# Expert weights in 1 MB pieces with single picks for the first two experts, and eight modulation slots moved to the second layer's attention

## What was changed

Every expert matrix is loaded as two halves of 1 MB with a semaphore of its own for the second (`w_second`). The order for an expert is first halves of gate and up, second halves of gate and up, then down in two. `gate_up` waits for the second halves in front of its ninth matmul, `down` in front of its fifth. PE signals half-way through `gate_up` and `down` (`gu_half`, `down_half`), and SP issues the first half of expert i at the half signal of expert i-3, the second at the whole one.

```diff
+            def part(l, i, m, half, before, e=None):
...
+                slot = 3 * (i % DEEP) + m
+                to, sem = wE[i % DEEP][:, m, 2048 * half:2048 * (half + 1)], (w_second if half else w_ready)[slot]
                 if m < 2:
-                    sp.dma_start(to, src.rearrange("a (p k) n -> (a p) (k n)", k=KC)).then_inc(sem, 16)
+                    src = src.rearrange("a (p k) n -> (a p) k n", k=KC)[:, 4 * half:4 * half + 4, :]
+                    sp.dma_start(to.rearrange("p (k n) -> p k n", k=4), src).then_inc(sem, 16)
...
+            PARTS = ((0, 0), (1, 0), (0, 1), (1, 1), (2, 0), (2, 1))
...
-                    for m in range(3):
-                        part(l, i, m, at("gu_main" if m < 2 else "down_main", l, i + (1 - DEEP)), e)
+                    for m, half in PARTS:
+                        left = ("gu" if m < 2 else "down") + ("_main" if half else "_half")
+                        part(l, i, m, half, at(left, l, i + (1 - DEEP)), e)
```

```diff
-                pick_pair(1)
+                pick_one(0)
+                turn_one(0)
...
+                def pick_one(e):
+                    if e == 0:
+                        pe.wait_ge(*at("one_hot_main", l, 1))
+                    for t in range(NT):
+                        for g in range(2):
+                            mm = pe.matmul(PS[CAP * g:CAP * (g + 1), 0, :], hotp[:, t, CAP * e:CAP * (e + 1)],
+                                           hperm[:, t, 512 * g:512 * (g + 1)], start=(t == 0), stop=(t == NT - 1))
+                    mm.then_inc(S("pick_one"), 1)
+                def turn_one(e):
...
+                    pe.wait_ge(*at("row_one", l, e + 1))
+                    for c in range(4):
+                        tr = pe.transpose(PS[:, 6, P * c:P * (c + 1)], ys[:, e, P * c:P * (c + 1)], ident)
+                    tr.then_inc(S("turned_one"), 1)
...
                 for e in range(E):
...
+                    if e == E - 1:
+                        down(0, e - 1, e)
                     gate_up(0, e, e + 1)
                     if e == 0:
                         index_pair(1)
+                        pick_one(1)
...
-                    if e:
+                    if 0 < e < E - 1:
                         down(0, e - 1, e)
                     if e == 1:
                         turn_pair(1)
                     turn_h(0, e + 1)
+                    if e == 0:
+                        turn_one(1)
```

For the last expert PE does `down` of expert 14 ahead of `gate_up` of 15, and ScalarE copies in that order. The check for further rounds is left out for the last two experts. VectorE does `places` and `rows` behind expert 1 instead of expert 0:

```diff
                 expert(0)
+                expert(1)
                 places(l)
                 rows(l)
-                for e in range(1, E):
+                for e in range(2, E):
```

```diff
-        MOD_WITHIN = {i: slot for i, slot in zip(range(0, 26, 2), [(0, j) for j in range(7, 12)] + [(1, j) for j in range(8)])}
-        MOD_BY_WO, MOD_BY_LOGITS, MOD_BY_RANKS = [(1, 8), (1, 9)], [(1, 10)], [(1, 11)]
+        MOD_WITHIN = ({i: slot for i, slot in zip(range(0, 26, 3), [(0, j) for j in range(7, 12)] + [(1, 0), (1, 1)])},
+                      {i: (1, j) for i, j in zip(range(1, 24, 3), range(4, 12))})
+        MOD_BY_LOGITS, MOD_BY_RANKS = [(1, 2)], [(1, 3)]
...
-            for j in range(10):
+            for j in range(2):
                 add("mod", 1, j)
...
+            for kind, l, j, s in (("wo", 0, 0, 2), ("wo", 0, 1, 5), ("mod", 1, 2, 3), ("mod", 1, 3, 4)):
+                add(kind, l, j, s)
...
-        jobs_b = [("qkv", 1, j) for j in range(6)] + [("wo", 1, j) for j in range(2)]
+        jobs_b = ([("qkv", 1, j) for j in range(6)] + [("mod", 1, j) for j in range(4, 10)] +
+                  [("wo", 1, j) for j in range(2)] + [("mod", 1, j) for j in (10, 11)])
```

More of the change, by code:

```diff
@@ L231, in hybrid_step_kernel @@
         place = {}
-        for kind, l, j, s, _u in jobs:
+        for kind, l, j, s in jobs:
             place[(kind, l, j)] = (s, uses[s])
@@ L245, in hybrid_step_kernel @@
         w_ready = [S(f"w_ready{s}") for s in range(3 * DEEP)]
+        w_second = [S(f"w_second{s}") for s in range(3 * DEEP)]
         def last_use(kind, l, j):
@@ L310, in _ @@
             sp.dma_start(cf[:], t_["consts"]).then_inc(S("ld_const"), 16)
-            for n, (kind, l, j, _s, _u) in enumerate(jobs):
+            for n, (kind, l, j, _s) in enumerate(jobs):
                 if n == 4:
@@ L733, in gate_up @@
                                            start=(k == 0), stop=(k == KC - 1))
+                        if k == 3 and not b:
+                            mm.then_inc(S("gu_half"), 1)
                     mm.then_inc(tile_sem(f"gu_{tag(b)}", l), 1)
@@ L742, in down @@
                 def down(b, e, nth):
-                    weights(2, e)
+                    weights(2, 0, e)
                     pe.wait_ge(*at(f"hT_{tag(b)}", l, nth))
@@ L748, in down @@
                     for f in range(4):
+                        if f == 2:
+                            weights(2, 1, e)
                         for g in range(2):
@@ L752, in down @@
                                            w[:, 1024 * f + 512 * g:1024 * f + 512 * (g + 1)], start=(f == 0), stop=(f == 3))
+                        if f == 1 and not b:
+                            mm.then_inc(S("down_half"), 1)
                     mm.then_inc(tile_sem(f"down_{tag(b)}", l), 1)
-                pick_pair(1)
+                pick_one(0)
+                turn_one(0)
                 pe.wait_ge(*at("nx_ready", l, 1))
@@ L803, in _ @@
                 o_transposes(l)
-                if l == 0:
-                    for slot in MOD_BY_WO:
-                        mod_slot(*slot)
                 project(l, "wo", 2, oT, oT_ready(l), lambda t, l=l: logits(l, t))
@@ L1227, in expert, with further @@
                 def expert(e):
+                    if e < E - 2:
+                        further(e)
+                    main(e)
+                def further(e):
                     nx = dve.value_load(nxi[0:1, e:e + 1], min_val=0, max_val=5)
@@ L1523, in expert @@
                 def expert(e):
-                    further(e)
-                    silu(0, e + 1)
+                    if e < E - 2:
+                        further(e)
+                    if e < E - 1:
+                        silu(0, e + 1)
                     if e > 2:
@@ L1567, in _ @@
                 oT_odd(l)
-                if l == 0:
-                    for slot in MOD_BY_WO:
-                        take_mod(*slot)
                 route(l)
```

138 lines of the change are left out of this document (81 added, 57 removed).

## The computation

```python
for l in range(DEPTH):
    mp = modulation(c_ctx[None, :], w_mod[l], b_mod[l])   # six vectors: shift, scale, gate twice
    ms = modulation(c, w_mod[l], b_mod[l])
    h = modulate(rms_norm(x, g_attn[l]), m[0], m[1])
    x = x + m[2] * (attention(h) @ w_o)
    h = modulate(rms_norm(x, g_ffn[l]), m[3], m[4])
    x = x + m[5] * grouped_moe(h, w_router, ...)          # two of 16 experts for each token
...
def modulation(cvec, w, b):
    m = jax.nn.silu(cvec) @ w + b                         # 1024 x 6144 for each layer
# an expert: (silu(t @ w_gate[e]) * (t @ w_up[e])) @ w_down[e], three matrices of 2 MB
```

## Where the time went without the edit

| What | Before |
|---|---|
| Median of three runs | 1144.63 us |
| The profiled execution's own time | 1143.27 us |
| Its span, first to last instruction | 1141.5 us |
| Mean granted TensorE clock | 0.920 |
| PE busy | 940.8 us, 82% |
| VectorE (DVE), ScalarE (ACT), GpSimd (POOL) busy | 352.2, 211.6, 64.1 us |
| HBM read, mean rate | 306.27 MB, 285 GB/s |
| Chain that ended last | PE 61%, DMA 21%, DVE 8%, ACT 3% |

### Profiler output for the unedited kernel

One profiled execution on the slowest core, in us unless ns is written; L12 is line 12 of the kernel. 1 busy time (PEld: TensorE's weight loads), 2 busy tenths in 40 slices (PEclk: granted clock), 3 DMA queues, 4 the chain that ended last, 5 costly groups with the idle time before them and its releaser, 6 DMA issues.

```text
span 1141.5 us, 13744 instructions
## 1 busy us (share of the span) xinstructions
PE 940.8 (82%) x5348; PEld 469.8 (41%) x5348; DVE 352.2 (31%) x880; ACT 211.6 (19%) x554; POOL 64.1 (6%) x94
## 2 busy tenths in 40 slices
PE   1599899998799899897199998778958998989850
PEld 1344777746433333332044445454453333323210
DVE  1205544234622111110512023882564111211105
ACT  2202444111000000000220003771110000000012
POOL 2100010100100000000200000001000000000020
PEclk9899999997899999999589999789959999999975
DMA  9792999955899999999734034003376999999942
GB/s 281 269 355 74 340 397 386 402 205 212 352 386 427 420 421 420 422 410 403 277 145 139 1 133 174 25 1 129 120 297 235 395 422 420 423 425 409 418 146 106
DMA packets 81988, 325.91 MB, mean 286 GB/s; under 512 B 5660, under 2 KB 5932, under 8 KB 73708
## 3 DMA queue, kind: packets, MB, share of 16 engines
q1 hardware_dynamic: 65440, 280.90, 62.7%
q0 software_dynamic: 10704, 34.40, 8.4%
q10 hardware_dynamic: 5760, 9.44, 2.2%
HBM read 306.27 MB, written 18.55 MB: 285 GB/s over the span
## 4 chain that ended last, share of the span: by engine, by line
PE 61%; DMA 21%; DVE 8%; ACT 3%; issue 2%; SPq 2%; POOL 1%; ACTq 0%; DVEq 0%; POOLq 0%
PE PS L536 24%; PE PS L730 14%; DMA ring<-in_w_up_dram 10%; PE PS L750 7%; DMA work<-in_w_up_dram 5%; PE PS L616 3%; PE PS L514 3%; PE PS L583 2%; DMA modsb<-h_scratch,idxi 2%; PE PS L598 2%; DMA ring<-in_w_mod_dram 2%; PE PS L683 1%; SPq L272 1%; DMA work<-y_scratch,rti 1%; PE PS L660 1%
## 5 line engine op out<-in xcount | busy, mean ns | idle before, releaser
L536 PE MATMUL PS<-ring,work 128*128 128x512 f32 x624 | 277.7, 607 | 10.1 <-ACT work L1368 10.1
L536 PEld LDWEIGHTS PS<-ring,work 128*128 128x128 f32 x624 | 121.2, 195 | 162.0 <-issue 162.0
L730 PE MATMUL PS<-ring,gate_bc 128*64 128x512 f32 x704 | 159.2, 605 | 17.7 <-DMA ring<-in_w_up_dram 13.4
L1213 DVE TENSOR_TENSOR gate_bc<-gate_bc,PS 128x256 f32<-128x256 f32 x36 | 15.2, 421 | 285.2 <-ACT gate_bc L1496 283.8
L730 PEld LDWEIGHTS PS<-ring,gate_bc 128*64 128x64 f32 x704 | 53.5, 139 | 108.1 <-issue 104.7
L750 PE MATMUL PS<-ring,work 128*64 128x512 f32 x384 | 87.2, 595 | 2.3 <-issue 1.1
L514 PE MATMUL PS<-ring,cs 128*32 128x128 f32 x1536 | 50.7, 286 | 32.9 <-DMA ring<-in_w_mod_dram 29.3
L730 PE MATMUL PS<-work,gate_bc 128*64 128x512 f32 x320 | 75.2, 625 | 0.0
L1496 ACT ACTIVATE gate_bc<-PS 128x256 f32<-128x256 f32 x36 | 13.8, 384 | 316.0 <-PE PS L730 316.0
L514 PEld LDWEIGHTS PS<-ring,cs 128*32 128x32 f32 x1536 | 43.3, 115 | 38.3 <-DMA ring<-in_w_mod_dram 30.2
L616 PE MATMUL PS<-work,gate_bc 128*128 128x64 f32 (+1 forms) x336 | 49.4, 290 | 1.0 <-DVE work L978 0.5
(11 more groups left out here) (219 smaller groups left out, 824.6 us busy)
## 6 DMA issues: line engine op xcount, KB each, us to landing
ring<-in_w_mod_dram SPq DMA_DIRECT2D x24, 2048.0 KB, 20.8
ring<-in_w_gate_dram SPq DMA_DIRECT2D x22, 2048.0 KB, 19.9
ring<-in_w_down_dram SPq DMA_DIRECT2D x22, 2048.0 KB, 17.9
ring<-in_w_up_dram SPq DMA_DIRECT2D x22, 2048.0 KB, 24.4
work<-in_w_gate_dram SPq DMA_DIRECT2D x10, 2048.0 KB, 15.7
work<-in_w_up_dram SPq DMA_DIRECT2D x10, 2048.0 KB, 20.9
work<-in_w_down_dram SPq DMA_DIRECT2D x10, 2048.0 KB, 17.6
ring<-in_w_qkv_b_dram SPq DMA_DIRECT2D x6, 2048.0 KB, 22.1
```

The lines of the kernel that those rows point to most:

```text
L536: mm = pe.matmul(PS[:, 2 * t, :], lhs[:, k, P * t:P * (t + 1)], ring[:, s, 512 * k:512 * (k + 1)], start=(k == 0), stop=(k == KC - 1))
L730: mm = pe.matmul(PS[64 * g:64 * g + 64, 4 * b + 1, :], xTx[:, k, :] if b else xTp[:, k, CAP * (e % 2):CAP * (e % 2 + 1)], w[:, 0:2, 512 * ...
L1213: dve.tensor_tensor(hE[:, b, :], sg[:, b, :], PS[:, 4 * b + 1, 256:512], ALU.mult).then_inc(tile_sem(f"h_{tag(b)}", l), 1)
```

## On the chip

New time over old: 0.9845, so faster.

The changed kernel takes 1125.12 us (median of four runs, 1124.10 to 1127.02) against 1143.97 for the kernel before: ratio 0.9845, 95% interval 0.9818 to 0.9871. Forecast were 1131 and a range of 1116 to 1140. The profiled execution has a span of 1122.9 us instead of 1141.5, 18.6 less.

| Point of the trace | Before | After | Shift so far |
|---|---|---|---|
| Output projection of layer 0 starts | 219.23 | 202.34 | -16.9 |
| First gate/up, layer 0 | 299.72 | 280.54 | -19.2 |
| Down of expert 3 landed, layer 0 | 331.60 | 312.48 | -19.1 |
| Last weights of layer 0 landed | 527.48 | 512.08 | -15.4 |
| Last down of layer 0 ends | 538.75 | 515.73 | -23.0 |

What follows compares the result with a forecast made beforehand. Bounds: DMA engines in the expert stage, PE in layer 0's attention, VectorE in layer 1's. Terms -16.7 + 13 - 2 - 3 - 3.5 - 6.5 + 5 = -13.7 gave a median of 1131 us, range 1116 to 1140.

Steps and rivals of the forecast that it cites:

- Part 1: Layer 0: eight modulation slots leave, six from attention and two ahead of the output projection; -16.7 us.
- Part 2: Layer 1's attention: the same eight slots delay VectorE's row maxima, or run at half clock behind sub-norm pauses; +13 us.
- rival A: Layer 1's attention keeps its clock, so part 2 costs 5 us and the tails' half clock goes: 1121; chance 0.18.
- Part 3: Expert-stage fronts: picking the first experts singly starts the first gate/up sooner; -2 us in layer 0, -3 in layer 1.
- Part 4: Expert-stage tails: last expert's pieces are used as they land; -6.5 us in layer 1, -3.5 in layer 0.
- Part 5: Expert loads: gate and up rows shrink from 16 KB to 8 KB, giving more packets; +2.5 us per layer.
- D: Expert loads: the halves' rows move in 2 KB packets, 18 us per layer instead of 2.5: 1162; chance 0.06.
- rival E: Expert loads: each piece pays a start-up, one us for each of 72 further loads: 1203; chance 0.01.
- B: Fronts and tails give nothing, as handovers and half waits cost what they save: 1141; chance 0.09.
- C: Layer 1's attention falls to half clock for its whole length; part 2 is 46 us instead of 13: 1164; chance 0.06.

Runs made afterwards that it cites:

- the slots alone: The kernel before with only the eight modulation slots moved from layer 0 to layer 1's attention: 1138.22 us, ratio 0.9946 to the kernel before.
- pair pick: The changed kernel with the first two experts picked together, as in the kernel before: 1118.97 us, ratio 0.9768 to the kernel before.
- halves unused: The changed kernel with 1 MB pieces, but waits for whole matrices and the old order at the end: 1140.85 us, ratio 0.9972 to the kernel before.

## Review

### Why the prediction came out

Its mechanisms were right but for one. The time, 6 us off, came out in part by luck, since errors cancelled: against the profiled span -13.7 was forecast and -18.6 came; parts 2, 4 and 5 came out 3.3, 3.9 and 1.3 us better than forecast, part 3 came out 3.5 worse.

- **Part 1**, -16.7: measured -16.9. The step times of the earlier trace rows hold unchanged.
- **Part 2**, +13: measured +9.7 (attention 1 grew from 72.1 to 81.8), and 9.0 with the slots alone. The mechanism, VectorE's late row maxima, is in the rows. By their distances the narrow steps with three slots grew by 1.8 (1.0 was forecast: 0.5, twice 1.6, less 2.7), and the slots behind steps 10 and 16 cost 1.4 and 1.8 (1.6 each). Mis-sized were the half-clock slots, put at 3.6 each behind the pauses: behind step 13 the row maximum came 2.0 later (5.73 - 3.75, in a step that was slow before), but the next step took 2.32 where it had taken 3.21, so 1.1 is left; behind step 22 it was 2.4. The slot behind step 19 hid partly in the next pause (0.5). The narrow steps did keep full clock, as the 2.7 assumed (1.00 from 686 to 701 us, 0.65 over the same steps before); behind the pauses rival A did not come true.
- **Part 3**, -2 and -3: the step that failed. First gate/up came when forecast (6.97 and 7.41 us behind the pick against 6.7 and 7.5), but it was not what the queue lacked. The prediction itself worked out that the first down would come later, and still took a gain, in layer 1 because "every early load has landed". There the first down starts 1.8 us later, and expert 3's down landed 39.1 us behind the pick before and after. In layer 0 it landed 38.9 behind the pick where it was 40.4, but 37.3 with the pair pick and all else as changed, and 41.2 with single picks and halves unused: the halves earned that. The runs put single picks at a loss of 2.5 and 2.1 us in the traces, 5 to 9 in the times.
- **Part 4**, -6.5 and -3.5: 7.6 in each tail, of which layer 0's store and gathers, waiting among the next layer's loads, took back 2.35 (3 was charged). Behind the last down of layer 1 a further 1.15 us was saved, 0.8 of it in the store, 2.45 instead of 3.23; over all runs this stretch varies from 40.7 to 42.0 us. By the runs the order of the last two experts gave 3.0 of each 7.6.
- **Part 5**, +2.5 per layer: +3.7 and 0.0 in the two traces; over all kernels some 2, and nothing by the means when it is counted from the first down's start. Rivals D and E are gone: 5.6 KB a packet with all its small ones, 417 GB/s, and a wait of one us for each piece would show at once in the stretch of 12 experts. The 12.3 us that rival E took for a load on an empty queue were not that: another 2 MB load was under way, issued at 307.5 and landed at 322.6.
- **The rivals' prices**: B, fronts and tails that give nothing, should have been 1131 + 15 = 1146 by the forecast's own terms (5 for the fronts, 10 for the tails), not 1141. C is gone: the granted clock was 0.90 and above but for 0.70 over 9 us behind the second pause, and attention 1 grew by 9.7.

### What to carry to other kernels

At the start of a load-bound stage, look for the release that the queue is dry for, and which engine's order sets it: work that makes the first consumer start sooner can make that release later. Work that has to be added to a stage costs least in the pauses that the stage already has, and there it can return what it costs, by keeping TensorE's clock. A tail is cut by the order of the last consumers as well as by smaller pieces, and smaller pieces alone gained nothing that could be told here.

### What the runs showed of the hardware

- Filling two pauses (4.46 and 4.47 us before the change) with two slots each made attention 1 9.8 us shorter with the same work in it (81.8 to 72.0).
- An issue of SyncE takes 0.3 to 0.8 us with up to seven 1 MB pieces under way in the changed kernel, and over 1.5 us in 66 of 86 issues with eight or nine, up to 7.1. With 2 MB loads before, it was over 1.5 us in 7 of 23 issues with five or six under way, up to 6.5. Loads in 2 KB rows are slower sooner: with three of them under way, 6 MB, the next such issue took 2.1 to 7.0 us in 21 of 22 cases in the two traces. So it is not the bytes under way alone. The second qkv load, in 2 KB rows behind a full queue, took 14.9 us to issue in the changed kernel and 15.5 before.
- Alone on the queue a 1 MB piece landed 4.9 to 5.1 us after its issue (twelve cases in the changed kernel). In the full queue the pieces land at best 2.47 to 2.5 us apart, up to 424 GB/s for 1.05 MB: what a lone load needs beside its bytes does not show there.
- The Trainium skill's page "DMA: Bandwidth & Descriptors", section "Anatomy of one DMA", fits a DMA that GpSimd issues as 2 us of fixed cost and its bytes; the prediction carried that over to SyncE's loads. By that fit a piece would need some 4.4 us, an estimate from that page; alone it needed 5.0 here, and in the full queue no fixed part is seen.
- The same stretch of 12 experts with the same 2 MB loads varies from 195.9 to 200.6 us between layers and kernels. The two shortest, 195.9 and 196.4, are those in which expert 3's down, from whose landing it is counted, landed latest behind the first down's start (15.9 us, 13.3 to 13.9 in the others); why it did is not shown.
